# Expert layers with a router on rows normed afterwards, a gather over contiguous columns ahead of the shares, and another order of the first weight loads

## What was changed

- The router runs on transposed x that has not been normed; the factor of each row enters as the scale of the softmax's exponential. The normed rows that the gather needs are written beside it, in an order in which a block of 128 columns is contiguous.
- The gather reads contiguous columns, in two halves, each with its own copies; pick_t is made for the first group of experts and then for the rest; the shares and their transposes come behind the first gather.
- The top-32 search reads the transposed affinities out of PSUM in its first round, with no copy ahead.
- In layer 0 two expert units are loaded into far slots during the hyena mixer, ahead of the output panels. When the far slots are free, they are filled ahead of the main ones, in both layers.

```diff
+def pe_turned_raw(k, i):
+    pe, ps = k.nc.tensor, k.ps
+    key = ("ex", i)
+    o = [ps.take(pe, "turn", key, h) for h in range(2)]
+    for tt in range(NT):
+        pe.wait_ge(*ps.dve("out2", i, tt).at("out2", i, tt))
+        for h in range(2):
+            for j in range(4):
+                c = 4 * h + j
+                last = pe.transpose(o[h][:, j // 2, (j % 2) * T + tt * P:(j % 2) * T + tt * P + P],
+                                    k.x[:, tt, c * P:(c + 1) * P], k.ident[:, :])
+            if tt == NT - 1:
+                last.then_inc(*ps.full("turn", key, h).up("turn", key, h))
+    for h in range(2):
+        ps.give("turn", key, h)
 def pe_experts(k, i):
     pe, ps = k.nc.tensor, k.ps
-    pe_turned(k, ("ex", i))
+    pe_turned_raw(k, i)
...
+    for g in range(NG):
+        pe_group(k, i, g)
+def pe_shares(k, i):
+    pe, ps = k.nc.tensor, k.ps
...
-    for g in range(NG):
-        pe_group(k, i, g)
+def pe_gather(k, i, g, b):
+    pe, ps = k.nc.tensor, k.ps
+    o = ps.take(pe, "xg", i, g, b)
+    for c in range(4):
+        for tt in range(NT):
+            at = (4 * b + c) * P
+            last = pe.matmul(o[:, c // 2, (c % 2) * P:(c % 2 + 1) * P], k.xn[:, tt, at:at + P],
+                             k.pick_t[:, tt, g * P:(g + 1) * P], start=tt == 0, stop=tt == 1)
+    last.then_inc(*ps.full("xg", i, g, b).up("xg", i, g, b))
+    ps.give("xg", i, g, b)
 def pe_group(k, i, g):
     pe, ps = k.nc.tensor, k.ps
-    o = ps.take(pe, "xg", i, g)
-    for d in range(ND):
-        for tt in range(NT):
-
-            at = d // 4 * 4 * P + d % 4
-            last = pe.matmul(o[:, d // 4, (d % 4) * P:(d % 4 + 1) * P], k.xn[:, tt, at:at + 4 * P - 3:4],
-                             k.pick_t[:, tt, g * P:(g + 1) * P], start=tt == 0, stop=tt == 1)
-    last.then_inc(*ps.full("xg", i, g).up("xg", i, g))
-    ps.give("xg", i, g)
-    pe.wait_ge(*ps.act("xg", i, g).at("xg", i, g))
-    pe.wait_ge(*ps.dve("xg", i, g).at("xg", i, g))
+    pe.wait_ge(*k.pick.at(i, g > 0))
+    for h in range(2):
+        pe.wait_ge(*k.xn_dve.at(("ex", i), h))
+        pe.wait_ge(*k.xn_act.at(("ex", i), h))
+    for b in range(2):
+        pe_gather(k, i, g, b)
...
                 unit = ("up2", i, g, e, b, r0)
+                if e + b == 0:
+                    pe.wait_ge(*ps.act("xg", i, g, r0 // 4).at("xg", i, g, r0 // 4))
+                    pe.wait_ge(*ps.dve("xg", i, g, r0 // 4).at("xg", i, g, r0 // 4))
                 pe.wait_ge(*k.ring.got(unit))
...
+    if g == 0:
+        pe_shares(k, i)
...
+def four(t, tt, b, apart):
+    half = t[:, tt, b * 4 * P:(b + 1) * 4 * P]
+    return half.rearrange("p (m c) -> p c m", c=4) if apart else half.rearrange("p (c m) -> p c m", c=4)
...
+def act_sums(k, l, key):
+    a = k.nc.scalar
+    for tt in range(NT):
+        a.wait_ge(*k.ps.dve("out2", l, tt).at("out2", l, tt))
+        i = a.activation(k.xn[:, tt, :], k.x[:, tt, :], ACT.Square, accum_out=k.ss[:, tt:tt + 1])
+    i.then_inc(*k.sumsq.up(key))
+def act_rows(k, key):
+    a = k.nc.scalar
+    a.wait_ge(*k.mean.at(key))
+    a.activation(k.rs[:, 0:NT], k.rs[:, 0:NT], ACT.Sqrt).then_inc(*k.root.up(key))
+    for tt in range(NT):
+        if tt == 0:
+            a.wait_ge(*k.vstep.at("rstd", key))
+        a.activation(four(k.xn, tt, 1, False), four(k.x, tt, 1, True), ACT.Copy, scale=k.rs[:, tt:tt + 1]).then_inc(*k.xn_act.up(key, tt))
...
 def act_experts(k, i):
     a, ps = k.nc.scalar, k.ps
-    gain = k.gains("ffn_norm_g_2", i)
-    act_turned(k, ("ex", i), gain)
+    act_sums(k, i, ("ex", i))
+    act_turned(k, ("ex", i), k.gains("ffn_norm_g_2", i))
+    act_rows(k, ("ex", i))
     a.wait_ge(*ps.dve("rt", i).at("rt", i))
-    a.activation(k.aff_t[:, :, :], k.aff_t[:, :, :], ACT.Exp).then_inc(*k.aff_exp.up(i))
-    act_copy(k, ("shareT", i), k.shareT[:, :, :], tiles(ps.of("shareT", i)), ps.full("shareT", i).at("shareT", i))
+    for tt in range(NT):
+        m = a.activation(k.aff_t[:, tt, :], k.aff_t[:, tt, :], ACT.Exp, scale=k.rs[:, tt:tt + 1])
+    m.then_inc(*k.aff_exp.up(i))
     for g in range(NG):
-        key = ("xg", i, g)
-        a.wait_ge(*ps.full(*key).at(*key))
-        for d in range(4):
-            m = a.activation(k.xgT[:, d, :], ps.of(*key)[:, 0, d * P:(d + 1) * P], ACT.Copy, scale=k.xg_gain[:, i, d:d + 1])
-        m.then_inc(*ps.act(*key).up(*key))
+        for b in range(2):
+            key = ("xg", i, g, b)
+            a.wait_ge(*ps.full(*key).at(*key))
+            for c in range(2):
+                m = a.activation(k.xgT[:, 4 * b + c, :], ps.of(*key)[:, 0, c * P:(c + 1) * P], ACT.Copy,
+                                 scale=k.xg_gain[:, i, 4 * b + c:4 * b + c + 1])
+            m.then_inc(*ps.act(*key).up(*key))
...
+        if g == 0:
+            act_copy(k, ("shareT", i), k.shareT[:, :, :], tiles(ps.of("shareT", i)), ps.full("shareT", i).at("shareT", i))
...
-    dve_added(k, "out2", 0, (ps.full("out2", 0, 0).at("out2", 0, 0), k.ring.used.at("out2", 0, len(HY_OUT) - 1)))
-    dve_normed(k, ("ex", 0), k.x, lambda v: None)
+    dve_added(k, 0, 0, ps.full("out2", 0, 0).at("out2", 0, 0))
...
 def dve_experts(k, i):
     v, ps, s = k.nc.vector, k.ps, k.st
+    dve_added(k, i, 1, k.ring.used.at("out2", i, len(AT_OUT if i else HY_OUT) - 1))
     v.memset(k.eones, 1.0).then_inc(*k.vstep.up())
     v.wait_ge(*k.vstep.last())
-    gain = k.gains("ffn_norm_g_2", i)
-    dve_turned(k, ("ex", i), gain)
+    key = ("ex", i)
+    v.wait_ge(*k.sumsq.at(key))
+    v.tensor_scalar(k.rs[:, 0:NT], k.ss[:, 0:NT], 1.0 / D, EPS, ALU.mult, ALU.add).then_inc(*k.mean.up(key))
+    dve_turned(k, key, k.gains("ffn_norm_g_2", i))
+    v.wait_ge(*k.root.at(key))
+    v.reciprocal(k.rs[:, 0:NT], k.rs[:, 0:NT]).then_inc(*k.vstep.up("rstd", key))
+    v.wait_ge(*k.vstep.at("rstd", key))
+    for tt in range(NT):
+        v.tensor_scalar(four(k.xn, tt, 0, False), four(k.x, tt, 0, True), k.rs[:, tt:tt + 1], None, ALU.mult).then_inc(*k.xn_dve.up(key, tt))
...
-    dve_copy(k, ("affT", i), k.affT, ps.of("affT", i)[0:N_EXP, 0, 0:T], ps.full("affT", i).at("affT", i))
-    v.wait_ge(*ps.dve("affT", i).at("affT", i))
+    v.wait_ge(*ps.full("affT", i).at("affT", i))
     for r in range(CAP // 8):
-        src = k.ework if r else k.affT
+        src = k.ework if r else ps.of("affT", i)[0:N_EXP, 0, 0:T]
         dve_step(k, v.max(out=k.etop8[:, :], in_=src))
-        dve_step(k, v.match_replace(out=k.ework, in_to_replace=k.etop8[:, :], in_values=src, imm_value=TINY))
+        m = v.match_replace(out=k.ework, in_to_replace=k.etop8[:, :], in_values=src, imm_value=TINY)
+        if r:
+            dve_step(k, m)
+        else:
+            m.then_inc(*ps.dve("affT", i).up("affT", i))
+            v.wait_ge(*ps.dve("affT", i).at("affT", i))
...
-    for tt in range(NT):
-        m = v.tensor_tensor(k.pick_t[:, tt].rearrange("p (e r) -> p e r", r=CAP), k.slots_t[:, tt, :].unsqueeze(2).broadcast_to((P, N_EXP, CAP)),
-                            k.iota[:, :].unsqueeze(1).broadcast_to((P, N_EXP, CAP)), ALU.is_equal)
-    dve_step(k, m)
+    for n, (e0, e1) in enumerate(((0, 4), (4, N_EXP))):
+        for tt in range(NT):
+            m = v.tensor_tensor(k.pick_t[:, tt].rearrange("p (e r) -> p e r", r=CAP)[:, e0:e1],
+                                k.slots_t[:, tt, e0:e1].unsqueeze(2).broadcast_to((P, e1 - e0, CAP)),
+                                k.iota[:, :].unsqueeze(1).broadcast_to((P, e1 - e0, CAP)), ALU.is_equal)
+        m.then_inc(*k.pick.up(i, n))
+    v.wait_ge(*k.pick.at(i, 1))
+    def gathered(g):
+        for b in range(2):
+            key = ("xg", i, g, b)
+            v.wait_ge(*ps.full(*key).at(*key))
+            for c in range(2):
+                m = v.tensor_scalar(k.xgT[:, 4 * b + 2 + c, :], ps.of(*key)[:, 1, c * P:(c + 1) * P],
+                                    k.xg_gain[:, i, 4 * b + 2 + c:4 * b + 3 + c], None, ALU.mult)
+            m.then_inc(*ps.dve(*key).up(*key))
...
-    ring.order += list(range(SLOTS, SLOTS + MORE))
+    ring.order = list(range(SLOTS, CLEAR[i])) + ring.order + list(range(CLEAR[i], SLOTS + MORE))
...
-CLEAR = SLOTS + 3
+CLEAR = (SLOTS + 6, SLOTS + 3)
 def sp_early(k, i):
     ring = k.ring
-    main, ring.order = ring.order, list(range(CLEAR, SLOTS + MORE))
-    for unit in expert_units(k, i)[:SLOTS + MORE - CLEAR]:
+    main, ring.order = ring.order, list(range(CLEAR[i], SLOTS + MORE))
+    for unit in expert_units(k, i)[:SLOTS + MORE - CLEAR[i]]:
         ring.load(k.nc.sync, *unit, runs=True)
...
+    sp.wait_ge(k.met.h, 4 * 3)
+    early = sp_early(k, 0)
     sp_out(k, 0, HY_OUT)
-    sp_experts(k, 0, 0)
+    sp_experts(k, 0, early)
```

More of the change, by code:

```diff
@@ L272, in __init__ @@
         self.gate_sig = sem("gate_sigmoid")
+        self.pick = sem("picked")
         self.final = sem("final_rows")
@@ L1856, in act_hyena @@
     act_att_step(k, 0, 2)
-    def added(a, tt):
-        a.wait_ge(*ps.dve("out2", 0, tt).at("out2", 0, tt))
-    act_normed(k, ("ex", 0), k.x, added)
+    a.wait_ge(*k.vstep.at("one"))
```

(57 more changed lines are left out.)

## The program it belongs to

```python
def rms_norm_2(x, g):
    xf = x.astype(jnp.float32)
    y = xf * lax.rsqrt(jnp.mean(xf * xf, axis=-1, keepdims=True) + NORM_EPS)
    return (y * g.astype(jnp.float32)).astype(x.dtype)

def expert_choice_ffn(xn, w_router, w_gate, w_up, w_down):
    B, T, D = xn.shape
    cap = EC_CAPACITY_FACTOR * T // N_EXPERTS       # 2 * 256 / 16 = 32 tokens an expert
    aff = jax.nn.softmax((xn @ w_router).astype(jnp.float32), axis=-1)
    g, idx = lax.top_k(jnp.swapaxes(aff, 1, 2), cap)
    xg = xn[bidx, idx]
    hid = jax.nn.silu(jnp.einsum('becd,edf->becf', xg, w_gate)) * jnp.einsum('becd,edf->becf', xg, w_up)
    y = jnp.einsum('becf,efd->becd', hid, w_down) * g[..., None].astype(xn.dtype)
    return jnp.zeros_like(xn).at[bidx, idx].add(y)
```

## Where the time went without the edit

| | |
|---|---|
| median of 3 runs | 2050.59 us (2050.46 to 2055.97) |
| the profiled execution, its own time | 2047.88 us |
| span of its profile | 2046.6 us |
| TensorE (PE) / VectorE (DVE) / ScalarE (ACT) busy | 88% / 40% / 31% of the span |
| mean granted TensorE clock | 0.945 of full speed |
| DMA, slices 24 to 29 of 40, in GB/s (expert layer 0) | 351 426 425 426 425 426 |
| DMA, slices 33 to 40 of 40, in GB/s (end of mixer 1, expert layer 1) | 211 279 425 425 425 426 425 239 |

### Profiler output for the unedited kernel

How to read it: one execution, slowest core, us unless ns; L and a number is a source line. 1 busy time by engine, 2 the same in 40 slices (tenths; PEclk the granted TensorE clock), 3 DMA queues, 4 the chain that set the end, 5 groups by cost and what they waited for, 6 DMA issues and landing times.

```text
span 2046.6 us, 30236 instructions
## 1 busy us (share of the span) xinstructions
PE 1801.2 (88%) x13286; PEld 1345.9 (66%) x13286; DVE 825.5 (40%) x1292; ACT 638.8 (31%) x959; POOL 107.3 (5%) x102
## 2 busy tenths in 40 slices
PE   7999999999999899978998869968878778978695
PEld 7989899999989899976685444433324544424241
DVE  4688456546596566435434331000103531101011
ACT  5686345445766355432302110000001330000001
POOL 6100000015000000000001000000000000000000
PEclk9999999999999999998999979979888998988797
DMA  6343355555333455535130289999997156999995
GB/s 217 129 168 118 126 171 187 187 184 187 119 124 135 144 177 184 175 102 180 62 134 31 93 351 426 425 426 425 426 420 258 52 211 279 425 425 425 426 425 239
DMA packets 147436, 480.77 MB, mean 235 GB/s; under 512 B 6114, under 2 KB 117033, under 8 KB 122666
## 3 DMA queue, kind: packets, MB, share of 16 engines
q1 hardware_dynamic: 146025, 476.27, 60.6%
q0 software_dynamic: 864, 1.45, 0.4%
q10 hardware_dynamic: 416, 1.11, 0.2%
HBM read 477.77 MB, written 1.05 MB: 234 GB/s over the span
## 4 chain that ended last, share of the span: by engine, by line
PE 73%; DMA 11%; DVE 10%; ACT 4%; issue 2%; DVEq 0%; SPq 0%; ACTq 0%
PE psum L1330 14%; DMA more_ring<-in_exp_w_down 10%; PE psum L517 10%; PE psum L519 10%; PE psum L518 10%; PE psum L980 4%; PE psum L1351 3%; PE psum L1313 3%; PE psum L1147 3%; PE psum L995 2%; PE psum L666 2%; DVE ring_lo L2040 2%; PE psum L1373 1%; PE psum L1062 1%; PE psum L1042 1%
## 5 line engine op out<-in xcount | busy, mean ns | idle before, releaser
L2040 DVE TENSOR_TENSOR ring_lo<-ring,w_hi 128x1024 fp32r<-128x1024 f32 (+1 forms) x236 | 277.3, 1187 | 238.2 <-ACT w_hi L1462 237.6
L1462 ACT ACTIVATE w_hi<-ring 128x1024 fp32r<-128x1024 f32 (+3 forms) x268 | 263.7, 1001 | 290.4 <-PE psum L519 244.9
L1330 PE MATMUL psum<-more_ring,xT 128*32 128x256 f32 x1920 | 223.5, 514 | 5.1 <-ACT xT L1907 5.1
L517 PE MATMUL psum<-xT_hi,w_hi 128*128 128x256 f32 x736 | 212.5, 289 | 4.8 <-DVE xT_lo L2082 3.1
L518 PE MATMUL psum<-xT_lo,w_hi 128*128 128x256 f32 x736 | 208.7, 283 | 0.0
L519 PE MATMUL psum<-xT_hi,ring_lo 128*128 128x256 f32 x736 | 208.5, 283 | 0.0
L1330 PEld LDWEIGHTS psum<-more_ring,xT 128*32 128x32 f32 x1920 | 90.8, 119 | 129.3 <-issue 121.8
L1351 PE MATMUL psum<-more_ring,low 128*32 128x512 f32 x576 | 111.7, 746 | 72.6 <-DMA more_ring<-in_exp_w_down 47.4
L517 PEld LDWEIGHTS psum<-xT_hi,w_hi 128*128 128x128 f32 x736 | 141.5, 192 | 10.1 <-DVE xT_lo L2082 3.9
L517 PE MATMUL psum<-x_hi,w_hi 128*128 128x256 f32 x512 | 143.6, 280 | 3.8 <-DVE x_lo L2001 3.8
L519 PE MATMUL psum<-x_hi,ring_lo 128*128 128x256 f32 x512 | 142.9, 279 | 0.0
(11 more groups left out here) (410 smaller groups left out, 3008.6 us busy)
## 6 DMA issues: line engine op xcount, KB each, us to landing
more_ring<-in_exp_w_down SPq DMA_DIRECT2D x48, 1536.0 KB, 30.9
more_ring<-in_exp_w_gate SPq DMA_DIRECT2D x40, 1536.0 KB, 25.7
more_ring<-in_exp_w_up SPq DMA_DIRECT2D x40, 1536.0 KB, 31.5
ring<-in_w_in SPq DMA_DIRECT2D x26, 1536.0 KB, 6.6
ring<-in_exp_w_gate SPq DMA_DIRECT2D x24, 1536.0 KB, 24.8
ring<-in_exp_w_up SPq DMA_DIRECT2D x24, 1536.0 KB, 27.1
ring<-in_w_up SPq DMA_DIRECT2D x20, 1536.0 KB, 7.0
ring<-in_w_down SPq DMA_DIRECT2D x16, 1536.0 KB, 6.7
```

The lines of the kernel that those rows point to most:

```text
L517: pe.matmul(o, w[0], x[0], start=start, stop=False, skip_group_check=shared)
L1330: last = pe.matmul(o[32 * j:32 * j + 32, b, 0:256], k.xgT[:, r0 + r, 32 * e:32 * e + 32], u[:, r, j:E_FF:3], start=r0 + r == 0, stop=r0 + ...
L1462: a.activation(hi, u, ACT.Copy).then_inc(*k.whi.up(n))
L2040: eng.tensor_tensor(lo, u, hi.bitcast(F32), ALU.subtract).then_inc(*k.wlo(n).up(n))
```

## Timing with the edit

Change in run time: -1.4%.

The changed kernel took 2023.78 us (median of 4 runs, 2021.16 to 2026.18); beside it the kernel before took 2053.09 us. The ratio is 0.986, with a 95% interval of 0.9844 to 0.9876: 25 to 32 us faster. The profiled execution took 2023.09 us, with a span of 2021.9 us against 2046.6.

What follows compares the result with a forecast made beforehand. Inside both expert layers the weight stream at 425 GB/s was taken as the bound, so an earlier first up matmul ends the layer earlier: 12.5 us a layer, 25 us for two, giving 2026 us, between 2018 and 2036; faster 0.93.

Steps and rivals of the forecast that it cites:

- the condition: Expert layers' start: ring full by about 1201.5 us; early units and far slots first suffice in layer 0, layer 1's queue long still.
- The head's sum: Last add into x to first up matmul, 34.2 us before: savings there sum to 12.5 us a layer.
- add into x to the router's end: Start of the expert layer: norm leaves the chain, half of transposes and half of router overlap, some copies count; 5.5 us saved.
- softmax and search: Between router and slots in the expert layer: the search loses one copy, 0.3 us saved.
- slots to the gather: Between slots and gather: 4.7 us pass, of which a short pick of about 0.6 stays; 4.1 us saved.
- gather and its copies: Before the first up matmul: 1.25 us of copies overlap, the 7.35 us gather may become 6; 2.6 us saved.
- The rival: Early units delay output panels, mixer ends some 10 us later, matmuls outrun ring: about 2054 us; same 0.04, slower 0.03.

## Review

### Why the prediction was right

2026 us were predicted, between 2018 and 2036, and 2023.78 us were measured, against 2050.59 us known then and 2053.09 us timed beside it.

**The cause.** In each of the two expert layers 12 slots of weights are full, or nearly so, when TensorE begins, and the rest of the layer is the time of a stream at 425 GB/s. The change brings the first expert matmul forward by 11.8 us in each layer, and the layers' last weights land 12.8 and 12.4 us earlier, counted from the last add into x. That this is cause and effect is shown by lengthening the head, the way from that add to the first expert matmul, alone: with the first gather computed twice, 3.5 us more, each layer ended 3.7 us later. With the gathers of all later groups computed twice, some 21 us more work for TensorE, the layers ended within 0.3 us of where they had.

The link between the two is the first load that a returned slot lets out. Its issue in layers 0 and 1, first in the kernel before and then in the changed one (start us, us, what):

```profile
1217.59 0.33 SPq L148 DMA_DIRECT2D ring<-in_exp_w_gate  x1
1708.99 0.33 SPq L148 DMA_DIRECT2D more_ring<-in_exp_w_gate  x1
```

```profile
1207.07 0.33 SPq L148 DMA_DIRECT2D more_ring<-in_exp_w_gate  x1
1684.93 0.33 SPq L148 DMA_DIRECT2D more_ring<-in_exp_w_gate  x1
```

It stands 37.7 us behind the add before and 25.3 us after, 12.4 us less in each layer. From it to the landing of the last weights pass 315.3 to 315.7 us, in every layer of the six profiled executions whose ring was full by then, eleven of twelve; the twelfth follows under the condition. The 0.6 us between 11.8 and 12.4 lie in TensorE's first expert matmuls: before, the granted clock was 0.50 in 1215 to 1218 us, the level of 1.2 GHz, and the slot came back 3.5 us behind the first of them; after, the clock was 1.00 in 1203.5 to 1208 us, and it took 2.9 us. The prediction named no clock; this part was not foreseen.

```profile
1215.00:1218.00 3.00, 3.00 (x24) 1.43 (x21) 0.00 (x0) 0.29 (x1) 0.00 (x0) 0.50 0.06 22
```

(The kernel before: length, busy time of PE, PEld, DVE, ACT and POOL, granted clock, DMA share, GB/s.)

**The head's sum.** 12.5 us a layer were predicted, 11.8 are in the trace of layer 0 up to the first up matmul. By terms, in us (in brackets the stretch before and after):

| term | predicted | measured |
|---|---|---|
| add into x to the router's end | 5.5 | 5.1 (12.5 to 7.4) |
| softmax and search | 0.3 | 0.0 (8.42 to 8.39) |
| slots to the gather | 4.1 | 4.1 (4.68 to 0.57) |
| gather and its copies | 2.6 | 2.6 (8.60 to 6.02) |

The first term came out near for a reason that is partly luck. The prediction takes the norm off the chain (3.3 us) and lets half of the 3.40 us of transposes and half of the router's 3.53 us overlap; that is 6.8 us, and it counts 5.5 "with some of the copies". In the trace the norm is gone, and only about 1.1 us of the transposes are left behind the add; but the router overlapped no more than before, it ran in one piece of 3.71 us from 1185.40 us. The gather's 6 us was given without a reason too: without its stride it took 6.01 us at a mean granted clock of 0.60, while the gather of the second group took 3.57 us at 1.00.

The search did lose its copy of 0.42 us. What took it back is the exponential: it now comes in two instructions, 0.52 us in place of 0.24, and waits for a table load of 1.28 us. The kernel before has this load as well, at 1188.65 us, while the router still ran; now the square root and the normed rows ahead of it on ScalarE put it into the chain. The load ends at 1189.77 us, while its other input is there at about 1189.6, so it costs some 0.2 us. This was not seen in the prediction.

**The condition.** The prediction said that the ring must be full by the new start, that two expert units loaded early and far slots filled first would see to that in layer 0, and that in layer 1 the queue had long been still. For layer 0 that was right, and it weighs more than its one sentence tells. With the loads alone the kernel took 2049.83 us against 2050.02 us, no gain at all: the ring was full 16 us before a slot came free. With the head alone it took 2032.40 us, and layer 0 gained only 3.0 of its 12.8 us: the hole that a shorter head can take away was some 4 us long there, and the stream, now without a hole, had more left to load (325.1 us from the first returned slot's load to the last landing). Neither part has a price of its own in layer 0: 0.0 us and 3.0 us alone, 12.8 us together. In layer 1 the head alone gains the whole 12.4 us, but "long" was too much: the queue fell still 12.7 us ahead of the first up matmul before, and 0.8 us ahead of it in the changed kernel. Of the holes some 4 us are left in each layer; more than that a still shorter head could not gain without further early loads, by estimate.

**The rival.** That the early units might hold back the output panels behind them in the queue, and with them the mixer's end, did not come about. The loads of the hyena mixer's input weights and of its output panels, in the kernel before and in the changed one:

```profile
946.58 101.65 SPq L148 DMA_DIRECT2D ring<-in_hy_w_in  x7
1058.23 21.09 SPq L148 DMA_DIRECT2D ring<-in_w_out  x3
```

```profile
948.54 101.65 SPq L148 DMA_DIRECT2D ring<-in_hy_w_in  x7
1060.18 21.09 SPq L148 DMA_DIRECT2D ring<-in_w_out  x3
```

The panels are issued 111.6 us behind the first input weights with and without early units, and the last add into x starts 233.1 to 233.3 us behind the first input weights in all six profiled executions, four with early units and two without. The add itself lies between 1178.0 and 1181.8 us, but that scatter arises ahead of this mixer.

**What stays open.** The medians timed side by side differ by 29 us, the spans of the profiled executions by 24.7, just below the interval's 25 to 32 us. The four times of the kernel before lie at 2050.5 and 2050.6 and at 2055.6 and 2056.0 us; 17 more of it, timed with the experiments, have a median of 2050.02 us, 26.2 us above the changed kernel. So most of the gap between 29 and 24.7 us looks like scatter of those four; of the changed kernel there are only four times.

### What to carry to other kernels

Where a stream fills a ring ahead of its consumer, look at the queue just before the consumer gives its first slot back. If it stands still there, the ring is full, and more prefetch alone is worth nothing: with the early loads alone the kernel took 2049.83 us against 2050.02 us. A shorter way to the consumer is then worth at most about the length of that hole: with the head alone the layer with a hole of some 4 us gained 3.0 us, that with one of some 16 us the whole 12.4 us. Once the hole is gone, prefetch counts again (9.8 us in layer 0); that a shorter head is then worth nothing was not run. So the two are sized together. Work that the consumer does behind its first release was free here, 21 us of it, while the stream stayed full.

### What the runs showed of the hardware

In the kernel before the gather read its stationary operand with a stride of four float32 (16 bytes), and this is paid in the weight loads. Groups by line and shape, with min/median/max of one in ns and first and last start in us; the kernel before in one gather of layer 0, then the changed kernel in the same place:

```profile
L1313 PEld LDWEIGHTS psum<-mainT,xn x31: 308/330/330, 1276.0 to 1282.9; 128*128 128x128 f32 x31
```

```profile
L1336 PEld LDWEIGHTS psum<-mainT,xn x32: 190/192/192, 1266.2 to 1270.0; 128*128 128x128 f32 x32
```

A gather of 32 pairs of load and matmul fell from 7.35 to 3.57 us, both at a granted clock of 1.00, the level of 2.4 GHz; that is a pair every 230 and every 112 ns, so the loads overlap, and the 330 and 192 ns are the length of one. The first gather of a layer fell only to 6.01 us: in layer 0 the granted clock was 0.60 in the mean of 1198 to 1204 us, partly the level of 1.2 GHz, after TensorE had stood almost idle during the search (0.59 us busy in 1190 to 1195 us, granted clock 0.50), and most of its loads took 333 ns. With the stride the first gather took no longer than the later ones, 7.35 us, at a mean clock of 0.82. So in this place the loss of the stride brought 1.3 us and not 3.8. The Trainium skill, "SBUF — State Buffer", in the section on the DMA port swizzle, says that SBUF has lines of 16 bytes and that each access that crosses to a new line pays a penalty; 330 against 192 ns agrees with that. The same note counts a stride of 4 fp32 as free; here that very stride was not, and the measurement decides.

The table load on the chain took 1.28 us. The Trainium skill, "ScalarE activation tables: per-element evaluation and per-set limits", in the section on what a function is on this engine, gives 1283 ns for one; the trace's 1283 ns is the same.
